# Seven block products for eight in a quarter of the units of five down projections

**Profiler page.** One profiled execution on the slowest core, in us unless ns is written; L12 is line 12 of the kernel. 1 busy time (PEld: TensorE's weight loads), 2 busy tenths in 40 slices (PEclk: granted clock), 3 DMA queues, 4 the chain that ended last, 5 costly groups with the idle time before them and its releaser, 6 DMA issues.

```text
span 2334.2 us, 31338 instructions
## 1 busy us (share of the span) xinstructions
PE 2321.5 (99%) x12066; PEld 1983.1 (85%) x12066; DVE 1582.1 (68%) x2487; ACT 1235.5 (53%) x1888; POOL 4.3 (0%) x11
## 2 busy tenths in 40 slices
PE   9999999999999999999999999999999999999998
PEld 7888888888888888888888888888888888888887
DVE  6897977777777557755768556776766556556555
ACT  6566766555555445544656555666444344345343
POOL 0000000000000000000000000000000000000000
PEclk9999999999999999999999999999999999999999
DMA  8545454555555655566664545764555655655664
GB/s 314 172 163 173 144 172 163 182 183 203 181 181 202 195 180 196 184 224 207 211 204 154 178 150 160 274 224 147 198 180 192 199 186 186 203 189 187 218 191 153
DMA packets 128628, 443.54 MB, mean 190 GB/s; under 512 B 13504, under 2 KB 20928, under 8 KB 127456
## 3 DMA queue, kind: packets, MB, share of 16 engines
q1 hardware_dynamic: 127264, 433.48, 56.4%
q0 software_dynamic: 928, 7.47, 0.9%
q10 hardware_dynamic: 288, 0.59, 0.1%
HBM read 435.72 MB, written 5.77 MB: 189 GB/s over the span
## 4 chain that ended last, share of the span: by engine, by line
PE 99%; DVE 0%; DMA 0%; ACT 0%; issue 0%; SPq 0%
PE bank L545 30%; PE bank L527 16%; PE bank L529 16%; PE bank L528 16%; PE bank L559 16%; PE bank L633 1%; PE bank L855 0%; PE bank L867 0%; PE bank L675 0%; DMA first_x<-in_xT 0%; PE bank L661 0%; PE bank L697 0%; PE bank L814 0%; PE bank L838 0%; PE bank L775 0%
## 5 line engine op out<-in xcount | busy, mean ns | idle before, releaser
L1555 DVE TENSOR_TENSOR lo_w<-raw_w,hi_w 128x1024 fp32r<-128x1024 f32 (+1 forms) x803 | 963.4, 1218 | 524.7 <-ACT hi_w L1044 522.2
L1044 ACT ACTIVATE hi_w<-raw_w 128x1024 fp32r<-128x1024 f32 (+1 forms) x803 | 831.4, 1051 | 576.8 <-PE bank L529 394.4
L545 PE MATMUL bank<-xT,hi_w 128*128 128x512 f32 x3000 | 718.9, 391 | 2.0 <-ACT hi_w L1044 2.0
L545 PEld LDWEIGHTS bank<-xT,hi_w 128*128 128x128 f32 x3000 | 550.8, 188 | 108.5 <-DVE xT L1768 2.2
L559 PEld LDWEIGHTS bank<-xT,lo_w 128*128 128x128 f32 x3000 | 386.2, 191 | 15.3 <-issue 0.3
L559 PE MATMUL bank<-xT,lo_w 128*128 128x256 f32 x3000 | 394.4, 283 | 0.0
L527 PE MATMUL bank<-hi_w,act_hi 128*128 128x512 f32 x864 | 336.1, 389 | 0.0
L528 PE MATMUL bank<-lo_w,act_hi 128*128 128x512 f32 x864 | 336.1, 389 | 0.0
L529 PE MATMUL bank<-hi_w,act_lo 128*128 128x512 f32 x864 | 336.1, 389 | 0.0
L527 PE MATMUL bank<-hi_w,xT 128*128 128x512 f32 (+1 forms) x672 | 265.4, 395 | 0.0
L529 PE MATMUL bank<-hi_w,xT 128*128 128x512 f32 (+1 forms) x672 | 260.9, 388 | 0.0
(11 more groups left out here) (358 smaller groups left out, 1579.9 us busy)
## 6 DMA issues: line engine op xcount, KB each, us to landing
raw_w<-in_w_up SPq DMA_DIRECT2D x216, 512.0 KB, 4.3
raw_w<-in_w_down SPq DMA_DIRECT2D x216, 512.0 KB, 3.7
raw_w<-in_w_gate SPq DMA_DIRECT2D x88, 512.0 KB, 4.3
raw_w<-in_w_in SPq DMA_DIRECT2D x72, 512.0 KB, 4.2
raw_w<-in_w_qk SPq DMA_DIRECT2D x63, 512.0 KB, 4.3
raw_w<-in_w_v SPq DMA_DIRECT2D x32, 512.0 KB, 3.8
raw_w<-in_w_o SPq DMA_DIRECT2D x32, 512.0 KB, 3.5
raw_w<-in_w_out SPq DMA_DIRECT2D x32, 512.0 KB, 3.9
```

Source lines behind the costliest of these rows:

```text
L545: last = e.matmul(pair[c][:, :], hi_w[:, slot, at:at + P], both[:, kt].rearrange("p h t -> p (h t)"), start=(kt == 0), stop=(kt == g.kts - ...
L1044: e.activation(hi_w[:, u % SPLIT_SLOTS, 0:unit_cols[u]], raw_w[:, u % RAW_SLOTS, 0:unit_cols[u]], ACT.Copy).then_inc(s["w_hi"], 1)
L1555: e.tensor_tensor(lo, raw_w[:, u % RAW_SLOTS, 0:unit_cols[u]], hi.bitcast(F32), ALU.subtract).then_inc(s["w_lo"], 1)
```

**Old kernel.**

| what | before |
|---|---|
| time, median of three runs | 2336.01 us (2335.5 to 2336.09) |
| profiled execution, its own time | 2336.05 us |
| its span | 2334.2 us |
| TensorE busy | 2321.5 us, 99% |
| VectorE busy | 1582.1 us, 68% |
| ScalarE busy | 1235.5 us, 53% |
| GpSimd busy | 4.3 us, 11 instructions |
| granted TensorE clock | 0.999 of full |

**Task.**

```python
# f32, 256 tokens x 2048; two blocks in a row on the same x
def first_block(x, ...):
    h = rmsnorm(x, attn_norm[l])
    ...                                                     # three kinds of attention, output product
    h = rmsnorm(x, ffn_norm[l])
    g = causal_dwconv(jnp.einsum('bsd,df->bsf', h, w_gate[l]), conv_w[l], conv_b[l])
    u = jnp.einsum('bsd,df->bsf', h, w_up[l])               # 2048 -> 5632
    x = x + jnp.einsum('bsf,fd->bsd', jax.nn.silu(g) * u, w_down[l])   # 5632 -> 2048
    return rmsnorm(x, final_norm)

def second_block(x, mem, ...):
    ...                                                     # mixers, cross attention
    # squared relu of an up product, 2048 -> 8192, then w_down, 8192 -> 2048, added to x, rmsnorm
```

**Change tried.** In five phases (`SEVENS`) the four column parts are taken two by two. Of the sixteen units of such a pair of parts, twice one unit of the left part and the unit with the same features of the right part are made one step (places 4 and 5, 10 and 11 of `SEVEN_ORDER`). That step is a product of a 2 x 2 matrix of token and feature blocks with a 2 x 2 matrix of feature and column blocks, and it is computed with seven block products (Winograd's form) in place of eight, each still three matmuls of 512 columns. Four banks of PSUM that the down projections did not use take products that go to more than one output block. GpSimd forms four sums of weight blocks, partly in place in the raw buffers; ScalarE and VectorE split two more weight tiles (128 x 1024 and 128 x 512) into parts. VectorE forms four sums of token blocks (128 x 128 each) in ten steps of the up projections, and after a pair of parts it adds the products to x in eleven passes, spread over three units, for the two adds of the left part. The order of the units changes accordingly.

```diff
+SEVENS = ("down1_0", "down1_1", "down2_0", "down2_1", "down2_2")
+SEVEN_ORDER = ((0, 0), (0, 1), (0, 3), (0, 4), (0, 2), (1, 2), (0, 5), (0, 7), (1, 0), (1, 1), (0, 6), (1, 6),
+               (1, 3), (1, 4), (1, 5), (1, 7))
...
+            def three(out, in_hi, in_lo, w_hi, w_lo, first):
+
+                e.matmul(out, in_hi, w_hi, start=first, stop=False, skip_group_check=True)
+                e.matmul(out, in_hi, w_lo, start=False, stop=False, skip_group_check=True)
+                return e.matmul(out, in_lo, w_hi, start=False, stop=True, skip_group_check=True)
+
+            def seven_products(u):
+
+                n, k1, tag = group_of[u], 2 * step_of[u], tag_of(u)
+                g, k2 = groups[n], k1 + 1
+                (out11, out21), (out12, _) = group_banks(n), group_banks(n + 1)
+                in_hi, in_lo = straight_in(g.stage)
+                pair = g.k0 // 2 + step_of[u]
+                sum_hi, sum_lo = pair_sums(pair, tag)
+                pair_hi, pair_lo, third_hi, third_lo, _ = weight_parts[tag]
+                (left_hi, right_hi), (left_lo, right_lo) = [[w[:, v % SPLIT_SLOTS] for v in (u, u + 1)] for w in (hi_w, lo_w)]
+                first, top, low = step_of[u] == 2, slice(0, P), slice(P, TOK)
+                k1_cols, k2_cols = slice(0, 512), slice(512, UNIT)
+                if g.fresh:
+                    e.wait_ge(s["token_lo"], summed_count(pair, tag))
+                if first:
+                    e.wait_ge(s[bank_out[n - 1][0]], bank_out[n - 1][1])
+                three(banks[4][:, :], in_hi[:, k1, top], in_lo[:, k1, top], left_hi[:, k1_cols], left_lo[:, k1_cols], first)
+                three(out11[:, :], in_hi[:, k2, top], in_lo[:, k2, top], left_hi[:, k2_cols], left_lo[:, k2_cols], False)
+                e.wait_ge(s["w_lo"], u + 2 - HALVED)
+                three(banks[5][:, :], in_hi[:, k1, low], in_lo[:, k1, low], right_hi[:, k1_cols], right_lo[:, k1_cols], first)
+                three(out12[:, :], sum_hi[:, 2], sum_lo[:, 2], right_hi[:, k2_cols], right_lo[:, k2_cols], first)
+                e.wait_ge(s["weight_lo"], 2 * (seven_units.index(u) + 1))
+                three(banks[6][:, :], sum_hi[:, 0], sum_lo[:, 0], pair_hi[:, k1_cols], pair_lo[:, k1_cols], first)
+                three(out21[:, :], in_hi[:, k2, low], in_lo[:, k2, low], pair_hi[:, k2_cols], pair_lo[:, k2_cols], False)
+                three(banks[7][:, :], sum_hi[:, 1], sum_lo[:, 1], third_hi[:, :], third_lo[:, :],
+                      first).then_inc(s["w_used"], 4)
...
+                    if u in seven_units:
+                        seven_products(u)
+                        continue
...
+                        e.wait_ge(s["weight_step"], 4 * seven_units.index(u - 1) + 2)
                     e.activation(hi_w[:, u % SPLIT_SLOTS, 0:unit_cols[u]], raw_w[:, u % RAW_SLOTS, 0:unit_cols[u]],
                                  ACT.Copy).then_inc(s["w_hi"], 1)
+                if u - 1 in seven_units:
+                    pair_hi, _, third_hi, _, third = weight_parts[tag_of(u)]
+                    e.wait_ge(s["weight_step"], 4 * seven_units.index(u - 1) + 4)
+                    e.activation(pair_hi[:, :], raw_w[:, (u - 1) % RAW_SLOTS, :], ACT.Copy).then_inc(s["weight_hi"], 1)
+                    e.activation(third_hi[:, :], third[:, :], ACT.Copy).then_inc(s["weight_hi"], 1)
+
+            def sums_to_hi(pair, tag):
+
+                e.wait_ge(s["token_step"], 4 * summed_count(pair, tag))
+                e.activation(pair_sums(pair, tag)[0], token_parts[tag][2], ACT.Copy).then_inc(s["token_hi"], 1)
+
+            def corner_copy(n):
+
+                e.wait_ge(s["w_used"], 2 * (groups[n].last + 1))
+                e.wait_ge(s["x_added"], add_count[groups[n].stage, groups[n].part] - TT)
+                e.activation(first_product(n), banks[4][:, :], ACT.Copy).then_inc(s["corner_copied"], 1)
...
+                    pair_hi, pair_lo, third_hi, third_lo, third = weight_parts[tag_of(u)]
+                    n = 2 * seven_units.index(u - 1)
+                    e.wait_ge(s["weight_hi"], n + 1)
+                    e.tensor_tensor(pair_lo[:, :], raw_w[:, (u - 1) % RAW_SLOTS, :], pair_hi[:, :].bitcast(F32),
+                                    ALU.subtract).then_inc(s["weight_lo"], 1)
+                    e.wait_ge(s["weight_hi"], n + 2)
+                    e.tensor_tensor(third_lo[:, :], third[:, :], third_hi[:, :].bitcast(F32),
+                                    ALU.subtract).then_inc(s["weight_lo"], 1)
...
+            def corners(n):
+
+                g, at = groups[n], 9 * seven_groups.index(n)
+                (x11, x12), (x21, x22) = [[x[:, t, (g.part + c) * 512:(g.part + c + 1) * 512] for c in range(2)] for t in range(TT)]
+                return at, x11, x12, x21, x22, first_product(n)
+
+            def corner_begin(n):
+
+                at, x11, x12, x21, x22, both = corners(n)
+                e.wait_ge(s["w_used"], 2 * (groups[n].last + 1))
+                e.wait_ge(s["x_added"], add_count[groups[n].stage, groups[n].part] - TT)
+                e.tensor_tensor(x11, group_banks(n)[0][:, :], x11, ALU.add).then_inc(s["corner_step"], 1)
+                e.tensor_tensor(x21, group_banks(n)[1][:, :], x21, ALU.add).then_inc(s["corner_step"], 1)
+                e.wait_ge(s["corner_copied"], seven_groups.index(n) + 1)
+                e.tensor_tensor(both, banks[6][:, :], both, ALU.add).then_inc(s["corner_step"], 1)
+
+            def corner_middle(n):
+
+                at, x11, x12, x21, x22, both = corners(n)
+                e.wait_ge(s["corner_step"], at + 1)
+                e.tensor_tensor(x11, banks[4][:, :], x11, ALU.add).then_inc(s["corner_step"], 1)
+                e.wait_ge(s["corner_step"], at + 3)
+                e.tensor_tensor(x21, x21, both, ALU.add).then_inc(s["corner_step"], 1)
+                e.tensor_tensor(x12, x12, both, ALU.add).then_inc(s["corner_step"], 1)
+                e.tensor_tensor(x22, x22, both, ALU.add).then_inc(s["corner_step"], 1)
+
+            def corner_end(n):
+
+                at, x11, x12, x21, x22, both = corners(n)
+                n_add = add_count[groups[n].stage, groups[n].part] - 1
+                e.wait_ge(s["corner_step"], at + 6)
+                e.tensor_tensor(x12, banks[5][:, :], x12, ALU.add).then_inc(s["corner_step"], 1)
+                e.wait_ge(s["corner_step"], at + 7)
+                e.tensor_tensor(x22, banks[5][:, :], x22, ALU.add).then_inc(s["corner_step"], 1)
+                e.wait_ge(s["corner_step"], at + 5)
+                e.tensor_tensor(x21, banks[7][:, :], x21, ALU.add).then_inc(s["x_added"], 1)
+                e.wait_ge(s["corner_step"], at + 9)
+                e.tensor_tensor(x22, banks[7][:, :], x22, ALU.add).then_inc(s["x_added"], 1)
...
+                    if summed_pair(pair, "1"):
+                        sums_to_hi(pair, "1")
...
+                if n in seven_groups:
+                    corner_copy(n)
...
+                if g.stage in SEVENS:
+                    e.wait_ge(s["corner_step"], 9 * (seven_groups.index(n - 1) + 1))
+                    e.wait_ge(s["x_added"], add_count[g.stage, g.part - 1])
...
+                    if u in corner_at:
+                        j, n_corner = corner_at[u]
+                        (corner_middle if j == 1 else corner_end)(n_corner)
...
+                    if u - RAW_SLOTS in seven_units:
+                        e.wait_ge(s["weight_lo"], 2 * (seven_units.index(u - RAW_SLOTS) + 1))
...
+            def weight_sums(u):
+
+                n, third = seven_units.index(u), weight_parts[tag_of(u)][4]
+                (w11, w21), (w12, w22) = [[raw_w[:, v % RAW_SLOTS, a:a + 512] for a in (0, 512)] for v in (u, u + 1)]
+                e.wait_ge(s[f"raw_landed{(u + 1) % RAW_SLOTS}"], 16 * ((u + 1) // RAW_SLOTS + 1))
+                e.wait_ge(s["w_lo"], u + 1 - HALVED)
+                if n:
+                    e.wait_ge(s["weight_lo"], 2 * n)
+                e.tensor_tensor(third[:, :], w22, w12, ALU.subtract).then_inc(s["weight_step"], 1)
+                e.wait_ge(s["weight_step"], 4 * n + 1)
+                e.tensor_tensor(w12, w12, w11, ALU.subtract).then_inc(s["weight_step"], 1)
+                e.wait_ge(s["weight_step"], 4 * n + 2)
+                e.tensor_tensor(w11, third[:, :], w11, ALU.add).then_inc(s["weight_step"], 1)
+                e.wait_ge(s["weight_step"], 4 * n + 3)
+                e.tensor_tensor(w21, w21, w11, ALU.subtract).then_inc(s["weight_step"], 1)
...
+            for u in seven_units:
+                if tag_of(u) == "1":
+                    weight_sums(u)
...
```

More of the change, by code:

```diff
@@ L75 @@
     "up2_rowed", "prod2", "act_hi2_done", "act_lo2_done",
+    "token_step", "token_hi", "token_lo", "weight_step", "weight_hi", "weight_lo", "corner_copied", "corner_step",
 ] + [f"band_{event}" for event in ("scored", "soft", "exped", "total", "turned", "pT", "mixed", "valued")
@@ L104, in __init__, with by_sevens @@
         self.last = first + self.n_units - 1
```

(101 more changed lines are left out.)

**Estimate beforehand.** The prediction took TensorE, busy 99% of the span, to set the time. Stalls of 20 to 45 us, typically 26, against 13.6 us saved made it 12 us slower: 2348 us, range 2322 to 2372.

**Outcome.** The edit cost 2.6% of the run time.

| what | before | after |
|---|---|---|
| time, median | 2336.05 us (2335.5 to 2337.7) | 2396.84 us (2394.19 to 2397.18) |
| ratio, 95% interval | | 1.0255 (1.0242 to 1.0268) |
| span of the profiled execution | 2334.2 us | 2395.1 us |
| granted TensorE clock, mean | 0.999 | 0.995 |

What follows compares the result with a forecast made beforehand.

Steps and rivals of the forecast that it cites:

- Saved: Down projections: 40 units take 21 matmuls for 24, 60 fewer at 0.227 us, 13.6 us saved if TensorE stays fed.
- Weight sums, first pairs: GpSimd's four sums plus about 3 us of copies and subtractions must fit about 8.2 us before TensorE needs them.
- the slower case: GpSimd steps at twice VectorE's time (0.69 us): the four take 5.5 us and end 0.3 us late, semaphores aside.
- the steady lead of the middle of a down projection: High part starts three units ahead, low part done 2.3 us later: about 8.2 us remain until the sums are needed.
- Second pairs: Second pair, six units on: raw buffer freed late, load some 8 us later, estimated 1 to 2.5 us of stall.
- Corner passes: Eleven VectorE passes for two adds, some 7.3 us in three units: low parts late, 1 to 2 us per column pair.
- The failing step: Sum of stalls over ten column pairs at 2 to 4.5 us each: 20 to 45 us, typically 26.
- The other side that the prediction named: GpSimd steps near 0.7 us, corners hidden by the three-unit lead: nearly whole saving stays, 2323 us; chance of faster 0.31.

**Why the prediction was right in direction and wrong in size.**

The main cause of the measured 60.8 us is that the four sums of weight blocks in each of the 20 steps of seven products were formed on GpSimd, in a chain longer than the lead of three units at which weights are prepared. With the same four sums on VectorE and nothing else changed the kernel took 2330.75 us, 66 us less than the change and 0.25% less than the kernel before, which took 2336.55 us beside it.

Each of the ten column pairs holds two such steps, here its first and its second pair of units. Of the seven block products of a step the fifth is the first that needs the sums.

- Saved: forecast 60 matmuls at 0.227 us, 13.6 us, all on the path. Right. With the GpSimd steps and the passes that add the products to x (the corner passes) cut to 8 columns the kernel took 2322.05 us, 14.5 us under the kernel before.
- Weight sums, first pairs: the forecast had 8.2 us of lead and about 3 us of copies and subtractions beside the four GpSimd steps; at twice VectorE's time the parts would be 0.3 us late, and the sum of stalls had nothing for it. The mechanism was right, the size was not. The lead was 8.1 us at best, counted to the fifth block product (the prediction says the third block of seven matmuls, but its 8.2 us fit the fifth product), and the work beside the steps 3.0. A GpSimd step took 1.29 us (1.87 times VectorE's 0.69), and with 1.37 us from start to start the four would have taken the 5.5 us of the slower case. But the fourth took 2.15 us, since VectorE's low part of the next unit ran beside it. When that low part was held back until the step was done, the step took 1.28 us and the kernel 19.5 us less. So the four steps took 6.3 us, the chain from the low part of the left unit to the fifth block product 9.4, and the best pairs waited 1.3 us.
- In five of the ten first pairs, those behind the up projections, the low part is done 7.0 us before the fifth block product instead of 8.1, and the wait is 2.3 to 2.4 us. The prediction took the steady lead of the middle of a down projection for all. The ten first pairs waited 18.6 us together.
- Second pairs: forecast 1 to 2.5 us each, since the raw buffer is freed late and so loaded late. They waited 1.4 to 2.6 us at the fifth block product, and three of them also 0.4 to 1.4 us for the right unit: 26.2 us together, just above the upper end. The mechanism was right: in nine of the ten ScalarE stood idle for the load before it could form the high part of the left unit (0.2 to 2.1 us); the first of them is shown below. In the kernel after ScalarE waited 47 times for a load of `w_down`, 73.4 us in all, in the kernel before never.

```profile
794.24 1.06 ACT L1141 ACTIVATE hi_w<-raw_w 128x1024 fp32r<-128x1024 f32 x1 [2.12 <-DMA raw_w<-in_w_down]
```

- Corner passes: forecast 1 to 2 us per column pair. 13.4 us over ten pairs, 1.3 each. Right; once the weight sums are in time they cost 8.0 us (2330.06 us with the GpSimd steps alone cut to 8 columns, 2322.05 with the corner passes cut as well).
- Left out: TensorE's clock. Behind seven of the waits it ran at half speed (1.2 GHz) for 3.4 us, about 11.9 us lost in all. The prediction priced a wait at its own length.

The failing step is thus the sum of 20 to 45 us of stalls, typically 26: measured were 74 us (60.8 + 13.6). It put two terms at nothing, the first pairs (18.6 us) and the clock (an estimated 11.9 us), 30.5 us together. The two terms that it did price came to 39.6 us (26.2 and 13.4), inside its 20 to 45, but the forecast stood near the low end. The last 4 us or so are mostly the slower first matmul behind each wait. Even with the forecast's lower bounds for second pairs and corner passes (10 us each) the two missing terms give 50.5 - 13.6 = 37 us, 2373 us.

The other side that the prediction named, 2323 us with steps of 0.7 us and hidden corner passes, came about in part, with the steps on VectorE, where one took 0.69 us: that kernel kept 5.8 of the 13.6 us saved, and the corner passes were not hidden (9.0 us of waits behind them). VectorE's 51.6 us more work (1679.0 to 1730.6 us busy) cost little: 2330.75 us against 2330.06 with the sums cut to 8 columns on GpSimd.

The Trainium skill, GPSIMD Engine Reference, section "Elementwise — side-by-side cycle accounting", gives a two-input f32 sum of 2048 columns 1.96 times VectorE's time; the trace is near it, with 1.87 times at 512 columns. The Trainium skill, SBUF — State Buffer, section "Who interferes with whom", states that a VectorE instruction with two SBUF inputs contends with a GpSimd instruction that reads SBUF; the trace agrees, with 2.15 against 1.28 us.

Not tried: keeping the sums on GpSimd with more lead, by more buffers or an earlier start.

**What to carry to other kernels.**

An idle engine is a free worker only off the path: before work moves to it, add up the whole chain from the buffer that starts it to the instruction that needs it, and set it against the shortest lead that the buffers give, not the steady one. Take the lengths of the steps with both engines at work, not each alone: here the last of four steps took 2.15 us beside VectorE and 1.28 without. And price a TensorE wait with the clock that it may cost afterwards: here seven of 16 waits of about 2 us or more were followed by 3.4 us at half clock.

**What the runs showed of the hardware.**

- A GpSimd sum of two 128x512 f32 tiles in SBUF took 1.29 us, 0.20 us at 8 columns, and dependent steps started 1.37 us apart; on VectorE 0.69 and 0.73 us.
- A VectorE subtraction of two SBUF tiles (128x1024) that started 0.24 us ahead of a GpSimd sum lengthened the sum by 0.86 us in all 20 cases, and was itself hardly slower: 1.25 against 1.23 us.
- In the changed stages TensorE's 16 longest waits were 1.97 to 2.44 us. Behind seven of them the granted clock fell to half for 3.41 us, behind the other nine it did not, nor behind the shorter ones (up to 1.73 us). What picks the seven was not looked into.
